# q, k and v projected in pairs of column tiles with seven block products, and the inverse root taken by ScalarE and VectorE

**Profiler page.** The page is one execution under the profiler, slowest core; times in us unless marked ns, Lnnn a source line. Parts: engine busy times, 40 slices in busy tenths (PEclk is TensorE's granted clock), DMA queues, the critical chain, the costliest instruction groups (busy, mean ns, idle before and its releaser), DMA issues.

```text
span 2057.5 us, 27183 instructions
## 1 busy us (share of the span) xinstructions
PE 2049.7 (100%) x9680; PEld 1700.8 (83%) x9680; DVE 1366.5 (66%) x1629; ACT 882.2 (43%) x1659; POOL 1259.9 (61%) x950
## 2 busy tenths in 40 slices
PE   9999999999999999999999999999999999999999
PEld 8898877888888888888888888878888888888887
DVE  5896544788878645338769964438888786453484
ACT  6624664343233334324655256543432343443242
POOL 3367444776769667554723664447766697675545
PEclk9999999999999999999999999999999999999999
DMA  7103232313431343413421122233134213434132
GB/s 277 52 32 103 88 103 98 95 60 74 94 75 52 83 82 75 141 52 117 144 89 47 42 98 97 87 104 97 52 83 96 65 52 82 92 72 143 42 133 103
DMA packets 108006, 183.63 MB, mean 89 GB/s; under 512 B 13664, under 2 KB 23136, under 8 KB 107872
## 3 DMA queue, kind: packets, MB, share of 16 engines
q1 hardware_dynamic: 88656, 151.13, 22.9%
q0 software_dynamic: 9216, 16.78, 5.9%
q10 hardware_dynamic: 10000, 13.98, 1.9%
HBM read 139.90 MB, written 41.95 MB: 88 GB/s over the span
## 4 chain that ended last, share of the span: by engine, by line
PE 96%; DVE 2%; ACT 1%; DVEq 0%; issue 0%; DMA 0%; SPq 0%; ACTq 0%
PE acc L725 81%; PE aux L794 6%; PE acc L794 4%; DVE flo L1531 1%; PE aux L869 1%; PE aux L888 1%; PE aux L879 1%; PE aux L903 1%; PE aux L831 0%; PE acc L831 0%; PE aux L845 0%; ACT fhi L995 0%; DVEq L1795 0%; DVE csum_lo L1531 0%; DMA allp<-cols 0%
## 5 line engine op out<-in xcount | busy, mean ns | idle before, releaser
L656 POOL TENSOR_TENSOR wlo<-raw,whi 128x512 fp32r<-128x512 f32 x392 | 550.6, 1406 | 491.8 <-ACT whi L995 490.8
L725 PE MATMUL acc<-fhi,whi 128*128 128x512 f32 x2024 | 793.3, 392 | 2.0 <-DVE v L1528 2.0
L725 PE MATMUL acc<-fhi,wlo 128*128 128x512 f32 x2024 | 788.9, 390 | 0.0
L725 PE MATMUL acc<-flo,whi 128*128 128x512 f32 x2024 | 788.6, 390 | 0.0
L725 PEld LDWEIGHTS acc<-fhi,whi 128*128 128x128 f32 x2024 | 380.1, 188 | 83.5 <-issue 4.3
L725 PEld LDWEIGHTS acc<-fhi,wlo 128*128 128x128 f32 x2024 | 380.1, 188 | 79.3
L725 PEld LDWEIGHTS acc<-flo,whi 128*128 128x128 f32 x2024 | 380.3, 188 | 77.2
L656 POOL TENSOR_TENSOR wlo<-wsum,whi 128x512 fp32r<-128x512 f32 x210 | 299.1, 1424 | 210.3 <-ACT whi L995 209.6
L995 ACT ACTIVATE whi<-raw 128x512 fp32r<-128x512 f32 x392 | 245.2, 626 | 385.0 <-PE acc L725 331.1
L1535 DVE SCALAR_TENSOR_TENSOR aux<-conv,allp,aux 128x1024 f32<-128x1024 f32 x232 | 299.0, 1289 | 20.4 <-issue 0.9
L995 ACT ACTIVATE whi<-wsum 128x512 fp32r<-128x512 f32 x210 | 131.9, 628 | 203.8 <-PE acc L725 159.9
(11 more groups left out here) (210 smaller groups left out, 2486.3 us busy)
## 6 DMA issues: line engine op xcount, KB each, us to landing
raw<-wstream SPq DMA_DIRECT2D x392, 256.0 KB, 2.7
md<-prev POOLq DMA_DIRECT2D x64, 256.0 KB, 4.2
x<-x SPq DMA_DIRECT2D x32, 256.0 KB, 5.0
md<-prev SPq DMA_DIRECT2D x32, 256.0 KB, 3.6
out<-x ACTq DMA_DIRECT2D x32, 256.0 KB, 2.1
mx<-md SPq DMA_DIRECT2D x24, 256.0 KB, 5.1
xrow<-x_rows SPq DMA_DIRECT2D x8, 512.0 KB, 6.8
qd<-qst ACTq DMA_DIRECT2D x16, 256.0 KB, 2.2
```

The lines of the kernel that those rows point to most:

```text
L656: nc.gpsimd.tensor_tensor(wlo[:, f % SLOTS, :], src, whi[:, f % SLOTS, :].bitcast(F32), ALU.subtract).then_inc(lo_made, 1)
L725: mm = nc.tensor.matmul(dst, w, m[:, kt0 + k, cols], start=first and k == 0 and n == 0, stop=last and k == UK - 1 and n == 2, skip_group_c ...
```

**Old kernel.**

- time, median of 3: 2060.28 us (2059.11 to 2060.38)
- span of the profiled execution: 2057.5 us
- PE busy: 2049.7 us (100%), 9680 matmuls
- DVE busy: 1366.5 us (66%), 1629 instructions
- ACT busy: 882.2 us (43%), 1659 instructions
- POOL busy: 1259.9 us (61%), 950 instructions
- chain that ended last: PE 96%, DVE 2%, ACT 1%
- PE waits the view of waits shows: 4.5 us in all, the longest 1.1 us
- DVE busy between 40 and 160 us: 18.7, 19.4, 16.5, 19.5, 18.2 and 18.6 of each 20 us
- granted TensorE clock: full in every slice

**Reference program.**

```
for each of 2 layers, x is (1024 tokens, 1024 channels), float32:
    h    = rms_norm(x, norm_g)
    proj = h @ w_in            # q 512, k 128, v 128, then twelve further parts
    q = apply_rope(rms_norm(q by head of 64, q_norm_g), cos, sin)
    k = apply_rope(rms_norm(k by head of 64, k_norm_g), cos, sin)
    o_a = window_attention(q, k, v, sinks)
    o_b = multiscale_pool(p, pool_mix, pool_scale)
    o_c = u * spatial_mix(layer_norm(v_sgu))
    o_d = silu(layer_norm(causal_conv(glu_a * sigmoid(glu_b))))
    mixed = sum over the branches of sigmoid(merge) * ((o * silu(z)) @ w_branch)
    x = x + mixed @ w_out

rms_norm(x, g)   = x * rsqrt(mean(x*x) + 1e-6) * g
apply_rope(x)    = [x1*cos - x2*sin, x2*cos + x1*sin]   # x1, x2: halves of the head
```

**Modification.** Q and KV are no longer stages with tokens as rows. They are pairs: KV one (k's tile with v's), Q two, of 84 matmuls each, and stand first after VS. All operands (B11, F6, F5, F7, B21, B22, F4) are made before or inside the pair KV. Gain and spread are split between ScalarE, GpSimd and VectorE. q and k come out with channels as rows; the squares are summed per head by TensorE with a matrix of ones in blocks, ScalarE takes the square root and VectorE the reciprocal of 128x1024 in pieces of 256. Rotation runs in that layout on VectorE. Only v is turned (8 transposes); q is stored to DRAM by 16 copies of halves, k's halves are swapped by four copies.

```diff
-PLAIN = (("VS", 8), ("Q", 8), ("KV", 4))
-STAGES = (("U", 2), ("ZC", 2), ...
+PLAIN = (("VS", 8),)
+STAGES = (("KV", 1), ("Q", 2), ("U", 2), ("ZC", 2), ...
-        X_SLOT = {(0, 0): S_B11, (0, 1): S_F6, (1, 0): S_F5, (1, 1): S_B21}
+        X_SLOT = {(0, 0): S_B11, (0, 1): S_F6, (1, 0): S_F7, (1, 1): S_B21}
...
 # GpSimd
+            def h_scale(L, half, ks):
+                for k in ks:
+                    t = 1 - half
+                    block_ = x_block(UK * half + k, t)
+                    pool.wait_ge(g_scaled, 8 * L + UK * half + k + 1)
+                    nc.gpsimd.tensor_tensor(block_, block_, spreads[:, t * HALF:(t + 1) * HALF], ALU.mult
+                                            ).then_inc(h_pooled, 1)
+            def form_7(L, n):
+                pool.wait_ge(form_made, form_n(L, MADE, "F5", n))
+                pool.wait_ge(h_scaled, 8 * L + 4 + 2 * (n + 1))
+                at = slice(2 * n, 2 * n + 2)
+                nc.gpsimd.tensor_tensor(x12[:, at, :], x22[:, at, :], x12[:, at, :], ALU.subtract).then_inc(f7_made, 1)
...
                         low(L, first, st, i, "p5")
+                        if st == "KV":
+                            pool.wait_ge(h_pooled, 8 * L + UK)
+                            form_7(L, 0)
+                            form_7(L, 1)
...
                         low(L, w21, st, i, "p7")
+                        if st == "KV" and L == 0:
+                            h_scale(L, 1, range(UK))
...
 # TensorE
-                token_major(L, "VS", 8)
-                token_major(L, "Q", 8)
-                token_major(L, "KV", 4, {0: lambda L=L: row_sums(L), 2: lambda L=L: sgu_mix(L, (0, 1))})
-                pe.wait_ge(sgu_taken, 4 * L + 2)
-                pair(L, "U", 0, {"p7": lambda L=L: sgu_mix(L, (2, 3))})
-                pair(L, "U", 1, {"p2": lambda L=L: (pe.wait_ge(ident_loaded, 16), turn_q(L, 0)),
-                                  "p4": lambda L=L: turn_q(L, 1)})
-                pair(L, "ZC", 0, {"p6": lambda L=L: turn_q(L, 2), "p2": lambda L=L: turn_q(L, 3)})
-                pair(L, "ZC", 1, {"p1": lambda L=L: turn_k(L)})
+                token_major(L)
+                pair(L, "KV", 0)
+                pair(L, "Q", 0, {"p1": lambda L=L: row_sums(L), "p4": lambda L=L: head_sums(L, 0)})
+                pair(L, "Q", 1, {"p6": lambda L=L: sgu_mix(L, (0, 1)), "p7": lambda L=L: turn_v(L)})
+                pair(L, "U", 0, {"p1": lambda L=L: head_sums(L, 1)})
+                pair(L, "U", 1, {"p6": lambda L=L: sgu_mix(L, (2, 3)), "p4": lambda L=L: head_sums(L, 2)})
+                for i in range(2):
+                    pair(L, "ZC", i)
...
 # in pair(): operands are awaited by halves
+                    if st == "KV":
+                        pe.wait_ge(form_ready, form_n(L, RESTS, NEEDS[q], 0))
+                        def half(q=q):
+                            pe.wait_ge(form_ready, form_n(L, RESTS, NEEDS[q], 1))
...
+            def head_sums(L, n):
...
+                for t in range(2):
+                    at = slice(t * HALF, (t + 1) * HALF)
+                    nc.tensor.matmul(aux[:, n % 2, at], bones_r[:], sqh[:, at], start=True, stop=False)
+                    mm = nc.tensor.matmul(aux[:, n % 2, at], bones_r[:], tmp_r[n][:, at], start=False, stop=True)
+                mm.then_inc(qk_summed, 1)
...
 # VectorE
+                for k in range(UK):
+                    h_scale(L, k, 0)
+                for k in range(UK, KT):
+                    h_scale(L, k, 1)
+                form_rest(L, "B11")
+                form(L, "F5")
+                dve.drain()
+                form(L, "F6")
+                form_rest(L, "F6")
+                form_rest(L, "F5")
+                form_rest(L, "F7")
+                form_rest(L, "B21")
+                sum_x(L, "KV", 0)
+                sum_v(L, "KV", 0)
+                form_rest(L, "B22")
+                form(L, "F4")
+                sum_22(L, "KV", 0, vraw[:, HALF:SEQ])
+                form_rest(L, "F4")
+                sum_12(L, "KV", 0, kraw[:, HALF:SEQ]).then_inc(taken["c"], 1)
+                sum_21(L, "KV", 0, vraw[:, 0:HALF]).then_inc(taken["d"], 1)
...
+            def root_inverted(e):
+                at = slice(e * 256, (e + 1) * 256)
+                nc.vector.reciprocal(sqs[:, at], sqs[:, at])
+            def rotate_k(L):
+                dve.wait_ge(rope_loaded, 32 * (L + 1))
+                dve.wait_ge(qk_root, 3 * L + 1)
+                for e in range(4):
+                    root_inverted(e)
+                scaled(kraw[:], kraw[:], allp[:, L, C_KA:C_KA + 1], cost[:], ALU.mult)
+                scaled(kt[:], kt[:], allp[:, L, C_KB:C_KB + 1], sint[:], ALU.mult)
+                dve.drain()
+                add(kt[:], kt[:], kraw[:])
+                dve.drain()
+                mul(kt[:], kt[:], sqs[:]).then_inc(roped, 1)
...
+                sum_21(L, "Q", 0, qhi[0][:, 0:HALF]).then_inc(taken["d"], 1)
+                rotate_k(L)
+
+                sum_x(L, "Q", 1)
                 mix_taken(L, 0)
                 mix_taken(L, 1)
+                sum_v(L, "Q", 1)
```

More of the change, by code:

```diff
@@ L329, in hybrid_block @@
         sgu_taken = sem("sgu_taken")
[L330 to L334, removed]
+        swapped = sem("swapped")
+        qk_squared = sem("qk_squared")
+        qk_added = sem("qk_added")
+        qk_high = sem("qk_high")
+        qk_low = sem("qk_low")
+        qk_summed = sem("qk_summed")
+        qk_root = sem("qk_root")
         v_copied = sem("v_copied")
@@ L399, in tile_bank, with form_n, xs_of @@
             return (acc, aux)[t // 4][:, t % 4 // 2, t % 2 * HALF:(t % 2 + 1) * HALF]
-        def kv_banks(c):
-            return aux[:, c, :].rearrange("p (t c) -> p t c", c=2 * P)
+        FORM_SRC = {"B11": (x11, S_B11), "B22": (x22, S_B22), "B21": (x21, S_B21), "F5": (x11, S_F5),
+                    "F7": (x12, S_F7), "F6": (f6, S_F6), "F4": (f6, S_F4)}
+        HIGHS = [(q, n) for q in ("B11", "F5", "F6", "F7", "B22", "B21", "F4") for n in range(2)]
+        RESTS = [(q, n) for q in ("B11", "F6", "F5", "F7", "B21", "B22", "F4") for n in range(2)]
+        MADE = [(q, n) for q in ("F5", "F6", "F4") for n in range(2)]
+        NEEDS = {"p1": "B11", "p6": "F6", "p5": "F5", "p7": "F7", "p2": "B21", "p3": "B22", "p4": "F4"}
+        QK_A = [kraw, qlo[0], qlo[1]]
+        QK_B = [kt, qhi[0], qhi[1]]
+        QK_AT = (("KV", 0), ("Q", 0), ("Q", 1))
+        def form_n(L, order, q, n):
+            return len(order) * L + order.index((q, n)) + 1
+        def xs_of(st, i):
+            return xs[:, (i + (st == "KV")) % 2, :]
         block = ctx.enter_context(nc.Block())
@@ L511, in store_blocks, with load_rope, swap_k, store_q @@
                     sp.dma_start(md[2 * i + r, t], prev[:, n, :]).then_inc(m_stored[n], 16)
+            def load_rope(L):
+                sp.wait_ge(form_ready, form_n(L, RESTS, "F4", 1))
+                sp.dma_start(cost[:], rope[0]).then_inc(rope_loaded, 16)
+                sp.dma_start(sint[:], rope[1]).then_inc(rope_loaded, 16)
+            def swap_k(L):
+                sp.wait_ge(taken["a"], bank_n(L, "a", ("KV", 0), 2))
+                sp.wait_ge(taken["c"], bank_n(L, "c", ("KV", 0), 2))
+                for r in range(4):
+                    sp.dma_start(kt[r * 32:(r + 1) * 32, :], kraw[(r ^ 1) * 32:((r ^ 1) + 1) * 32, :]
+                                 ).then_inc(swapped, 16)
+            def store_q(L, i):
+                sp.wait_ge(roped, 3 * L + 2 + i)
+                for r in range(4):
+                    for a, src in enumerate((qlo[i], qhi[i])):
+                        row = r // 2 * HD + a * 32
+                        sp.dma_start(qd[row:row + 32, 2 * i + r % 2, :], src[r * 32:(r + 1) * 32, :]
+                                     ).then_inc(q_stored[i], 16)
             def load_q(L, m):
                 for p in range(2):
-                    sp.wait_ge(q_stored[p], 16 * 4 * (L + 1))
+                    sp.wait_ge(q_stored[p], 16 * 8 * (L + 1))
                 if m >= 2:
                     sp.wait_ge(scored, L * TT + m - 1)
-                sp.dma_start(qs[:, m % 2, :, :, :].rearrange("p e j c -> p (e j c)"), qd[m]).then_inc(q_loaded[m % 2], 16)
+                for e in range(2):
+                    sp.dma_start(qs[:, m % 2, e, :, :], qd[:, :, (2 * m + e) * CHUNK:(2 * m + e + 1) * CHUNK]
+                                 ).then_inc(q_loaded[m % 2], 16)
             def store_o(L, m):
@@ L548, in _ @@
             for L in range(LAYERS):
[L549 to L558, removed]
+                if L:
+                    for k in range(KT):
+                        load_unit(L, "VS", k)
+                load_pair(L, "KV", 0)
+                load_pair(L, "Q", 0)
+                load_rope(L)
+                swap_k(L)
+                if L == 0:
+                    sp.dma_start(ident[:], ident_in).then_inc(ident_loaded, 16)
+                load_pair(L, "Q", 1)
+                load_pair(L, "U", 0)
+                load_pair(L, "U", 1)
```

(195 more changed lines are left out.)

432 lines of the change are left out of this document (153 added, 279 removed).

**After the run.** New time over old: 1.0498, so slower.

The changed kernel takes 2162.77 us (2160.91 to 2164.25) against 2060.33 us: ratio 1.0498, 95% interval 1.0483 to 1.0513. It is slower by 102 us, and the time lies far outside the range.

A forecast was written before the change was run, and what follows sets the result against it. TensorE was taken to bound the kernel, always busy at full clock. 2060 - 19 (matmuls) + 10 + 4 (KV operands) + 3 (k's rotation) = 2058 us, near 2049 at VectorE's short prices; 2053 us taken, range 2041 to 2065.

The forecast's parts named there:

- The saving of matmuls: Q and KV on TensorE: 67 us a layer become 58 us; 9.5 us a layer saved, 19 us in all, without waits.
- The rotations: VectorE, Q pairs: k's rotation, about 12 us in one piece, costs 1 to 2 us a layer; q's should hide.
- The operands of KV: TensorE waits in KV for VectorE's scaling, sums and splits: about 10 us in layer 0, 4 us in layer 1.
- The way to the other side: VectorE's and GpSimd's KV backlog lasts through the Q pairs in both layers: another 15 us, 2068 us; chance of slower 0.16.

**Why the prediction was wrong.**

I had forecast 2053 us, between 2041 and 2065 us, so a small gain; measured were 2162.8 us, a loss of 102 us. The main cause: the change takes 15 to 20 us of matmuls off TensorE, but VectorE's new work in front of it makes TensorE wait, and the waits lower its clock. There are two places. The rotations of q and k with their reciprocals cost 70.5 us: with them left out the kernel took 2092.3 in place of 2162.8 us. The making of the seven operands ahead of and inside the first pair costs about 44 us: with it left out the kernel took 2119.2 us. With both left out it took 2046.7 us, 13 us under the kernel before on the same chip.

**The saving of matmuls: right.** I had 252 matmuls of 512 columns a layer in place of 192 and 192 of half the width, with transposes and head sums about even, 19 us in all. The run without rotations and operands is 13 us faster than the kernel before, with 5.2 us of wait in it that its edit added.

**The rotations: the step that failed most.** I had put the waits for k's rotation at 3 us in all and said of q's rotations that they are cut up between the takes of PSUM banks and should hide, that is, cost nothing. The prices that I gave were right: a reciprocal of 128x256 takes 1.7 us, and k's rotation 12.4 us where I had 12. But for q's I gave none, and I never summed the work in one pair. The timeline of DVE in the changed kernel, the pair U 0 of layer 0, some of its lines:

```profile
153.98 3.36 DVE L1644 RECIPROCAL sqs<-sqs 128x256 f32<-128x256 f32 x2
157.43 1.15 DVE L1587 SCALAR_TENSOR_TENSOR tmp<-qlo,allp,sint 128x512 f32<-128x512 f32 x1
158.50 1.78 DVE L1587 SCALAR_TENSOR_TENSOR tmp<-qhi,allp,sint 128x512 f32<-128x512 f32 x1
160.35 1.62 DVE L1587 SCALAR_TENSOR_TENSOR qlo<-qlo,allp,cost 128x512 f32<-128x512 f32 x1
...
163.72 0.69 DVE L1580 TENSOR_TENSOR v<-xs,acc 128x512 f32<-128x512 f32 x1
...
169.85 3.36 DVE L1644 RECIPROCAL sqs<-sqs 128x256 f32<-128x256 f32 x2
...
177.93 0.68 DVE L1577 TENSOR_TENSOR oc<-oc,acc 128x512 f32<-128x512 f32 x1
...
184.14 0.69 DVE L1577 TENSOR_TENSOR oc<-oc,acc 128x512 f32<-128x512 f32 x1 [0.43 <-issue]
```

From 153.4 to 184.8 us VectorE stands still for 0.43 us only: 31 us of work, the takes of this pair among it, where TensorE needs 84 x 0.227 = 19 us for a pair. Some 6 us of the 31, an estimate from this timeline, are ops that took longer than their shortest (1.78 in place of 0.74 us); the other 25 us are more than the pair, too. However it is cut up, it can't hide inside that pair. Whether the same ops spread over the next pair as well would have hidden, no run shows. The take of v at 163.7 us releases TensorE at 164.6 after 3.1 us of waiting, and the take at 177.9 at 178.75 after 6.5 us. The second q rotation does the same in ZC 0, with waits of 2.1 and 5.7 us, and k's rotation in the second pair of Q makes TensorE wait 3.6 us a layer, where I had 1 to 2 us. With the reciprocals alone left out the kernel took 2125.4 us. So they are 37 us of the 70, and the rest is the multiplications and sums of rotating.

**The operands of KV: right in kind, a third of the size.** I had 10 us in layer 0 and 4 us in layer 1; the waits are 21 and 18 us, and leaving out the making of the operands gained 44 us. I had VectorE done with the operands of layer 0 at about 79 us; it finished the last one at 95 us. Three things were missed. VectorE scales later than I took it to: in layer 0 from 41.2 and not 35.5 us, in layer 1 from 1114 us, where it stood 15.8 us behind ScalarE's copy for the row sums. That order turned out to cost little: with the scalings moved ahead of it the kernel took 2159.5 us. The other engines are in the row, too: ScalarE rounds a sum of h only after the next weight's high part, and GpSimd makes that weight's sums after its scalings of h. And VectorE slows when GpSimd runs: with the scalings moved ahead, two sums beside GpSimd took 4.5 us, in place of the 2.4 us that they took while GpSimd stood still. With GpSimd's new work cut to ops of eight columns the kernel took 2143.9 us, 19 us less. What remains of the 44 us is in VectorE's row of scaling, sums and splits, 54 us long in layer 0 from 41 to 95 us with GpSimd beside it, and in ScalarE's roundings, for which VectorE stood still once in that stretch, for 3.6 us. No run shows how much falls to each.

The Trainium skill's page "SBUF — State Buffer", section "SBUF: two separate sides", says that VectorE and GpSimd share a pair of ports under an exclusive lock when VectorE reads two SBUF inputs and GpSimd reads SBUF: one waits until the other's instruction is done. By that rule both engines lose by running together; the 4.54 against 2.35 us on VectorE and the 15.3 against 11.8 us on GpSimd agree with it.

**The clock: left out of the sum.** TensorE ran at full clock in every slice before, and I priced each wait at its length. After the long waits it ran at 1.2 GHz (a granted share of 0.50) for some us, with matmuls 0.43 us apart in place of 0.23. Summed over the trace this cost 28 us, beside 95.5 us of idle time, where the kernel before had 7.8 us. With the rotations left out the idle time fell to 50 us and the clock's part to 8 us.

The Trainium skill's page "TensorE: Matmul & The Clock Gate", section "Terms", gives the penalty of a lower clock as about the throttled time times one less the granted share. Over the whole span, with the mean clock of 0.979, that is an estimate of 45 us. The trace gives 28 us, as part of the throttled time was idle anyway.

**The way to the other side** that I named was a backlog of VectorE and GpSimd from KV that goes on through the Q pairs, for 15 us. It did not happen: in the two Q pairs TensorE waits only once in each layer, the 3.6 us behind k's rotation. That this rival lay on the side of the loss was luck; the 88 us of new idle time lie inside KV and at the rotations, above all.

**What to carry to other kernels.**

When work moves to an engine with idle time on average, sum it for each stage that the bounding engine sets, with all that the stage already asks of it: 31 us of VectorE in a pair of 19 us can't be hidden by cutting it up. The mean says nothing of it: VectorE was busy for 66% of the span before and after. Changing a computation that takes its operands tile by tile into one that wants sums of whole blocks turns a stream into a barrier, and every engine that makes the operands stands in the row. And a wait of TensorE can cost more than its length: here 28 us of slower clock came with 88 us of new idle time.

**What the runs showed of the hardware.**

A reciprocal of 128x256 on VectorE takes 1.70 us, whereas a sum of two 128x1024 tiles takes 1.2 us with GpSimd at rest: about 5.7 times as long for an element. VectorE's ops on two SBUF operands took up to 2.4 times as long with GpSimd running (1.78 against 0.74 us for a scaling of 512). The granted clock fell to half within waits of 10.4 and 6.5 us. In the waits of 3.1 us it was full, and it fell to half about when the matmuls began again (0.64 in 164 to 166 us) or a little later (0.94 in 1238 to 1240 us, 0.50 in the 2 us after). Around one of 2.1 us, in 218 to 220 us, it stayed full.
